# Attention layer between two expert layers: seven stages over all tiles, or one pipeline over the tiles

**Trace summary.** The page is one execution under the profiler, slowest core; times in us unless marked ns, Lnnn a source line. Parts: engine busy times, 40 slices in busy tenths (PEclk is TensorE's granted clock), DMA queues, the critical chain, the costliest instruction groups (busy, mean ns, idle before and its releaser), DMA issues.

```text
span 2988.7 us, 36720 instructions; the slowest of 8 cores (2940.1 to 2988.7 us)
## 1 busy us (share of the span) xinstructions
PE 1905.8 (64%) x11939; PEld 1007.0 (34%) x12088; DVE 884.1 (30%) x1465; ACT 1028.1 (34%) x1675; POOL 672.7 (23%) x613
## 2 busy tenths in 40 slices
PE   2368878875084898997016656666632689999900
PEld 1134334442042454553013223333312345555500
DVE  1034344342410122222444641111124222222235
ACT  1234544553031233332253124444442233333313
POOL 2011121111120121222920002212225212212173
PEclk9699999998597999999558988888865799999955
DMA  9953323312499777766521220000023487887654
GB/s 169 155 104 79 75 68 79 88 45 63 84 181 253 198 190 172 184 186 198 172 71 19 21 34 1 1 1 1 1 71 88 104 204 177 201 188 188 171 197 176
DMA packets 100658, 348.29 MB, mean 117 GB/s; under 512 B 36431, under 2 KB 37919, under 8 KB 94330
## 3 DMA queue, kind: packets, MB, share of 16 engines
q0 software_dynamic: 54368, 204.98, 34.8%
q1 hardware_dynamic: 46108, 140.97, 12.7%
HBM read 530.47 MB, written 110.20 MB: 214 GB/s over the span
## 4 chain that ended last, share of the span: by engine, by line
PE 46%; issue 12%; DMA 12%; ACT 10%; POOL 9%; DVE 7%; SPq 2%; another core or an unknown queue 1%; ACTq 0%; DVEq 0%; POOLq 0%
PE ps L1276 9%; PE ps L1260 7%; PE ps L1264 7%; DMA pc_hg<-hx,pc_hidx 5%; PE ps L869 4%; PE ps L506 3%; PE ps L810 3%; PE ps L1650 3%; ACT pd_PT L1591 3%; DMA pb_wa<-ada_w 3%; PE ps L1667 3%; PE ps L1689 2%; SPq L1052 2%; ACT pc_hv L1181 2%; POOL pc1r_h L1102 1%
## 5 line engine op out<-in xcount | busy, mean ns | idle before, releaser
L1276 PE MATMUL ps<-pc_W,pc_AT 128*128 128x512 bf16 x1219 | 305.0, 385 | 50.3 <-ACT pc_y L1199 37.7
L1260 PE MATMUL ps<-pc_hv,pc_W 128*128 128x384 bf16 x1696 | 313.2, 328 | 10.5 <-DVE pc_AT L1427 5.3
L1264 PE MATMUL ps<-pc_hv,pc_W 128*128 128x384 bf16 x1696 | 313.3, 328 | 0.0
L810 PE MATMUL ps<-pb_wi,pb_hT 128*128 128x512 bf16 x1115 | 265.4, 386 | 2.3 <-issue 0.4
L1427 DVE TENSOR_TENSOR pc_AT<-ps,pc_sg 128x384 bf16<-128x384 f32 x212 | 118.3, 558 | 481.1 <-PE ps L1264 401.7
L1191 ACT ACTIVATE pc_sg<-ps 128x384 bf16<-128x384 f32 x212 | 104.1, 491 | 430.8 <-PE ps L1260 391.7
L1591 ACT ACTIVATE pd_PT<-ps 128x512 bf16<-128x512 f32 x312 | 162.8, 604 | 226.2 <-PE ps L1689 203.7
L1434 DVE COPY pc_y<-ps 128x512 f32<-128x512 f32 x159 | 110.0, 692 | 397.1 <-PE ps L1276 359.3
L1260 PEld LDWEIGHTS ps<-pc_hv,pc_W 128*128 128x128 bf16 x1696 | 166.2, 98 | 128.6 <-issue 15.3
L1181 ACT ACTIVATE pc_hv<-ps 128x1024 bf16<-128x1024 bf16 x159 | 156.4, 1022 | 150.3 <-PE ps L506 147.0
L1264 PEld LDWEIGHTS ps<-pc_hv,pc_W 128*128 128x128 bf16 x1696 | 167.0, 98 | 111.9 <-issue 3.6
(11 more groups left out here) (287 smaller groups left out, 2479.0 us busy)
## 6 DMA issues: line engine op xcount, KB each, us to landing
pc_W<-wall POOLq DMA_DIRECT2D x32, 3072.0 KB
yd<-pc_y SPq DMA_DIRECT2D x159, 512.0 KB
pb_wa<-ada_w POOLq DMA_DIRECT2D x48, 512.0 KB, 5.8
xd<-pb_x SPq DMA_DIRECT2D x18, 512.0 KB, 2.6
x_sb<-xd SPq DMA_DIRECT2D x18, 512.0 KB, 36.9
pb_x<-x SPq DMA_DIRECT2D x16, 512.0 KB, 5.2
pb_wi<-a_w_in POOLq DMA_DIRECT2D x8, 1024.0 KB, 62.0
out<-pf_ob SPq DMA_DIRECT2D x16, 512.0 KB, 2.7
```

The costliest lines, as they stand in the source:

```text
L810: mm = e.matmul(K.ps[n % 2][:, :], B.hT[i % 2][:, kk, :], B.wi[:, c, kk, :], start=(kk == 0), stop=(kk == 7))
L1260: mm = e.matmul(K.ps[c % 2][:, 0:VROWS], w[:, o:o + 128], hv[:, kk, :], start=(kk == 0), stop=(kk == 7))
L1264: mm = e.matmul(K.ps[2 + c % 2][:, 0:VROWS], w[:, o:o + 128], hv[:, kk, :], start=(kk == 0), stop=(kk == 7))
L1276: mm = e.matmul(K.ps[6 + half][:, :], at[:, f, t * 128:(t + 1) * 128], w[:, o:o + 512], start=(f == 0), stop=(f == 3))
```

**Timings so far.**

- time, median of 3 runs (lowest to highest): 3032.53 us (3004.36 to 3174.64)
- the profiled execution: its own time: 2990.26 us
- its span, slowest core; all cores: 2988.7 us; 2940.1 to 2988.7 us
- busy: PE, ACT, DVE, POOL: 1905.8, 1028.1, 884.1, 672.7 us
- chain that ended last, by engine: PE 46%, issue 12%, DMA 12%, ACT 10%, POOL 9%, DVE 7%
- mean granted TensorE clock, by core: 0.859 to 0.865 of full speed

**Task.**

```python
# layer 0: x = x + g1 * chunk_gmlp(...); the context likewise; then, over both:
out = moe(concat([hc2, h2]), ...)                 # sum over 2 chosen experts of gate * y
x = x + g2 * out[:, n_ctx:];  cx = cx + cg2 * out[:, :n_ctx]
# layer 1
h  = modulate(rmsnorm(x, norm1_g), sh1, sc1)      # and hc from cx
q, k, v = split(h @ w_qkv)                        # 16 query heads, 4 key heads of 64; kc, vc from hc
q, k = apply_rope(q), apply_rope(k)               # not the context's
p = softmax([sink, q kc / 8, q k / 8 where |i - j| <= 128])
x = x + g1 * ((p @ [vc, v]) @ w_o)
h2 = modulate(rmsnorm(x, norm2_g), sh2, sc2)
x = x + g2 * moe(h2, ...)                         # its router: sigmoid(h2 @ w_router)
return rmsnorm(x, final_g)
```

**Modification.** Everything between layer 0's last visit and layer 1's routing becomes one loop of 25 turns. In turn n a tile is gathered and summed (n + 3), squared and normed (n + 2), transposed (n + 1), projected to q, k and v and rotated (n), scored and weighted (n - 2), projected by w_o and added to x (n - 3), and normed again with its logits (n - 4). x is no longer kept in SBUF: a tile is read from DRAM, stored after the attention, and read again during layer 1's visits. q and k are projected with the tokens on the partitions, rotated by DVE with strided operands, and then transposed by PE; there is no permutation matmul. Scores use the 64 rows of a head, two heads side by side, instead of queries padded with zeros to 128 rows. Five kinds of work share three PSUM banks in turn (`bank_turns`). At the end the sum of experts and the final norm are one loop. The weights and rows of the attention are loaded during layer 0's last visits. The weights of layer 1's first three visits are requested before its routing.

```diff
--- before.py
+++ after.py
...
     load(1)
+    load(2)
     e.wait_ge(*M.route_dve(ROUTED))
...
+        if M.layer == 0 and v >= 16:
+            load_attn_weights(K, e, v - 16)
...
+def bank_turns():
+    out = []
+    for n in range(FIRST, LAST + 1):
+        if is_tile(n + 1):
+            out.append(("h", n + 1))
+        if is_x(n):
+            out += [("q0", n), ("q1", n)]
+        if is_tile(n):
+            out.append(("kv", n))
+        if is_x(n - 3):
+            out += [("ot", n - 3), ("y0", n - 3), ("y1", n - 3)]
+        if is_x(n):
+            out.append(("tq", n))
+        if is_tile(n):
+            out.append(("tk", n))
+        if is_x(n - 4):
+            out += [("h2", n - 4), ("lg", n - 4)]
+    return out
...
+def turn_bank(kind, t):
+    return 5 + BANK_TURN[kind, t] % 3
...
 def pool_attn(K, e):
...
+        e.wait_ge(*T.yz_dve(t + 1))
+        yw = T.yw[t % 2]
+        e.tensor_tensor(out=yw[:], in0=yw[:], in1=(T.cg2 if t < 2 else T.g2)[:], op=ALU.mult).then_inc(T.yg_pool.sem, 1)
...
+        e.tensor_tensor(out=T.x[t % 8][:], in0=T.x[t % 8][:], in1=yw[:], op=ALU.add).then_inc(T.x2_pool.sem, 1)
...
 def act_attn(K, e):
...
+        e.activation(out=T.PT[r % 2][:, :, 2 * j:2 * j + w, :].rearrange("p r k q -> p r (k q)"),
+                     in_=K.P[:, 2 * (s % 2):2 * (s % 2) + 2, 0:w * 256], func=AF.Exp, scale=0.125).then_inc(T.p_act.sem, 1)
...
+            e.activation(out=T.st[:, k, :], in_=T.st[:, k, :], func=AF.Sqrt, bias=K.eps[:, 0:1]).then_inc(T.root_act.sem, 1)
...
 def pe_attn(K, e):
...
+            for r in range(2):
+                h = slice(64 * r, 64 * r + 64)
+                mm = e.matmul(K.P[:, 2 * (s % 2) + r, c], k_at(T, kt)[h, g, :],
+                              T.qT[t % 3][h, 2 * g:2 * g + 2, :].rearrange("p a q -> p (a q)"), start=(m is None), stop=True)
...
 def dve_attn(K, e):
...
+        e.tensor_tensor(out=t1.rearrange("p (h d) -> p h d", d=64), in0=src.rearrange("p (h d) -> p h d", d=64), in1=cos,
+                        op=ALU.mult).then_inc(T.t1_dve.sem, 1)
+        s4 = src.rearrange("p (h a s f) -> p h a s f", a=2, s=2, f=16)
+        d4 = t2.rearrange("p (h a s f) -> p h a s f", a=2, s=2, f=16)
+        sin = T.sin[:, b, :].rearrange("p (a s f) -> p a s f", a=2, s=2)
+        for s in range(2):
+            i = e.tensor_tensor(out=d4[:, :, :, s, :], in0=s4[:, :, :, 1 - s, :],
+                                in1=sin[:, :, s, :].unsqueeze(1).to_broadcast([128, heads, 2, 16]), op=ALU.mult)
...
 def act_final(K, e):
...
+    for i in range(17):
+        if i < 16:
...
+            e.activation(out=Fn.yw[i % 3][:], in_=Fn.ya[i % 4][:], func=AF.Copy, scale=K.gate[:, 0, i:i + 1]).then_inc(Fn.yw_act, 1)
         if i >= 1:
...
+            e.activation(out=Fn.junk[:], in_=Fn.x[j][:], func=AF.Square, accum_out=Fn.ss[:, j:j + 1]).then_inc(Fn.sq_act, 1)
...
+            e.activation(out=Fn.ss[:, j:j + 1], in_=Fn.ss[:, j:j + 1], func=AF.Sqrt, scale=1.0 / D, bias=K.eps[:, 0:1]).then_inc(Fn.root_act, 1)
```

More of the change, by code:

```diff
@@ L153, in declare @@
     declare_attn(K, nc)
[L155 to L167, removed]
+    declare_final(K, nc)
 def declare_gmlp(K, nc, sm):
@@ L326, in declare_moe @@
     M.none = R.t("none", [128, 3 * MAXV], F32)
[L328 to L346, removed]
+    T, NV = len(M.tiles), M.NV
     M.tab_in = signal(K, "c_tab_in", 16)
     M.utri_in = signal(K, "c_utri_in", 16)
[L349 to L359, removed]
     M.sig_act = signal(K, "c_sig_act", 1)
@@ L1036, in sp_moe @@
     e.dma_start(out=M.rtab[:], in_=I.rtab).then_inc(M.tab_in.sem, 16)
-    if M.layer == 1:
-        e.dma_start(out=M.gm[:], in_=mod_row(K, 1, 4, 0)).then_inc(M.row_in.sem, 16)
-        e.dma_start(out=M.sh[:], in_=mod_row(K, 1, 3, 0)).then_inc(M.row_in.sem, 16)
-        for i, t in enumerate(M.tiles):
-            e.wait_ge(*M.h2_pool(i + 1))
-            e.dma_start(out=K.hx[t * 128:(t + 1) * 128, :], in_=M.h2[i % 4][:]).then_inc(M.hx_out[i % 4].sem, 16)
     for v, (kind, i) in enumerate(M.visits):
@@ L1049, in sp_moe, with after_visits @@
             e.dma_start(out=K.yd[r0 + t * 128:r0 + (t + 1) * 128, :], in_=M.y[q % 4][:]).then_inc(M.y_out[q % 4].sem, 16)
-        if M.layer == 0 and v == 2:
-            for t in M.tiles:
-                e.dma_start(out=K.x[:, t, :], in_=K.xd[t * 128:(t + 1) * 128, :]).then_inc(K.x_in, 16)
-    e.wait_ge(*M.down_pe(6 * M.NV))
-    all_weights(M, e)
-    for who in range(whos(M)):
-        e.dma_start(out=M.g2row[:, who, :], in_=mod_row(K, M.layer, 5, who)).then_inc(M.g2_in.sem, 16)
+        if M.layer == 0:
+            if v >= 12:
+                load_attn_row(K, e, v - 12)
+        else:
+            load_final_row(K, e, v)
 def wait_weights(M, e, v):
     e.wait_ge(*M.w_in[v % SLOTS](16 * (v // SLOTS) + 16))
-def all_weights(M, e):
+def after_visits(K, e, M):
+    e.wait_ge(*M.down_pe(6 * M.NV))
+    e.wait_ge(*M.y_act(3 * M.NV))
+    e.wait_ge(*M.y_dve(3 * M.NV))
     for v in range(M.NV - SLOTS, M.NV):
         wait_weights(M, e, v)
+    for q in range(4):
+        e.wait_ge(*M.y_out[q](16 * len(range(q, 3 * M.NV, 4))))
 def pool_moe(K, e, M):
@@ new lines, with turn_left @@
+BANK_TURNS = bank_turns()
+BANK_TURN = {key: i for i, key in enumerate(BANK_TURNS)}
+def turn_bank(kind, t):
+    return 5 + BANK_TURN[kind, t] % 3
+def turn_left(T, kind, t):
+    b = t - 2
+    return {"h": T.hT_act(t + 1), "q0": T.t2_dve(3 * b + 1), "q1": T.t2_dve(3 * b + 2),
+            "kv": T.v_dve(t + 1), "ot": T.oT_dve(b + 1), "y0": T.tmp_dve(2 * b + 1),
+            "y1": T.tmp_dve(2 * b + 2), "tq": T.qT_act(b + 1), "tk": T.kT_dve(t + 1),
+            "h2": T.h2T_act(b + 1), "lg": T.lg_dve(b + 1)}[kind]
@@ L1463, in sp_attn, with key_tiles, steps, step_at @@
+def key_tiles(t):
+    return [(0, None), (1, None)] + [(t + d, {-1: 0, 0: None, 1: 1}[d]) for d in (-1, 0, 1) if is_x(t + d)]
+def steps(t):
+    return (len(key_tiles(t)) + 1) // 2
+def step_at(t, g, j):
+    return sum(4 * steps(u) for u in range(2, t)) + g * steps(t) + j
+def k_at(T, t):
+    return T.kT[t if t < 2 else 2 + (t - 2) % 4]
+def v_at(T, t, g):
+    return T.v[:, t if t < 2 else 2 + (t - 2) % 5, g, :]
 def sp_attn(K, e):
     T, I = K.T, K.I
-    after_moe(K, e, K.M[0])
-    e.dma_start(out=T.cosT[:], in_=I.rope[0]).then_inc(T.rope_in.sem, 16)
@@ new lines, in sp_attn, with load_x @@
+    after_visits(K, e, K.M[0])
+    def load_x(t):
+        e.dma_start(out=T.x[t % 8][:], in_=K.xd[t * 128:(t + 1) * 128, :]).then_inc(T.x_in[t % 8].sem, 16)
+    load_x(0)
+    e.dma_start(out=T.cg2[:], in_=mod_row(K, 0, 5, 1)).then_inc(T.crow_in.sem, 16)
+    load_x(1)
+    e.dma_start(out=T.cgm1[:], in_=mod_row(K, 1, 1, 1)).then_inc(T.crow_in.sem, 16)
+    e.dma_start(out=T.csh1[:], in_=mod_row(K, 1, 0, 1)).then_inc(T.crow_in.sem, 16)
+    for t in range(2, 8):
+        load_x(t)
+    e.dma_start(out=T.maskf[:], in_=I.mask).then_inc(T.mask_in.sem, 16)
@@ new lines, in sp_attn @@
+    e.dma_start(out=T.esink[:], in_=I.sink_bc).then_inc(T.sink_in.sem, 16)
+    for n in range(FIRST, LAST + 1):
+        t = n - 4
+        if is_x(t):
+            e.wait_ge(*T.h2_pool(t - 1))
+            e.dma_start(out=K.hx[t * 128:(t + 1) * 128, :], in_=T.h2[t % 2][:]).then_inc(T.hx_out[t % 2].sem, 16)
+        if 8 <= n + 4 < NT:
+            if is_x(t):
+                e.wait_ge(*T.hm2_dve(t - 1))
+                e.wait_ge(*T.x3_out[t % 2](16 * ((t - 2) // 2) + 16))
+            else:
+                e.wait_ge(*T.hm1_dve(t + 1))
+            load_x(n + 4)
+        t = n - 3
+        if is_x(t):
+            e.wait_ge(*T.x3_pool(t - 1))
+            e.dma_start(out=K.xd[t * 128:(t + 1) * 128, :], in_=T.x[t % 8][:]).then_inc(T.x3_out[t % 2].sem, 16)
@@ new lines, with load_attn_row, load_attn_weights @@
+ATTN_ROWS = ((0, 5), (1, 1), (1, 0), (1, 2), (1, 4), (1, 3))
+def load_attn_row(K, e, n):
+    T = K.T
+    if n < 2:
+        e.dma_start(out=(T.cos, T.sin)[n][:], in_=K.I.rope[n]).then_inc(T.rope_in.sem, 16)
+    elif n < 8:
+        layer, vec = ATTN_ROWS[n - 2]
+        row = (T.g2, T.gm1, T.sh1, T.g1, T.gm2, T.sh2)[n - 2]
+        e.dma_start(out=row[:], in_=mod_row(K, layer, vec, 0)).then_inc(T.rows_in.sem, 16)
+def load_attn_weights(K, e, n):
+    T = K.T
+    if n < 4:
+        e.dma_start(out=T.wqkv[:, 2 * n:2 * n + 2, :], in_=pcf(K.I.b_w_qkv[n * 256:(n + 1) * 256, :])).then_inc(T.wqkv_in.sem, 16)
+    elif n < 6:
+        h = n - 4
+        e.dma_start(out=T.wo[:, 4 * h:4 * h + 4, :], in_=pcf(K.I.b_w_o[h * 512:(h + 1) * 512, :])).then_inc(T.wo_in.sem, 16)
@@ new lines, in act_attn, with square, weigh, leave @@
+def act_attn(K, e):
+    T, M = K.T, K.M[0]
+    after_visits(K, e, M)
+    last = None
+    def square(t, col, done, n):
+        nonlocal last
+        if last is not None:
+            e.wait_ge(*last)
+        e.activation(out=T.junk[:], in_=T.x[t % 8][:], func=AF.Square, scale=1.0 / 32.0, accum_out=col).then_inc(done.sem, 1)
+        last = done(n)
+    def weigh(t):
+        i = ORDER.index(t)
```

(275 more changed lines are left out.)

888 lines of the change are left out of this document (324 added, 564 removed).

**Forecast.** No engine was taken to bound the stretch between layers; its stages wait for one another. Gains of 363 us there and about 35 at the end made 3032 - 398 = 2634, predicted as 2635 us, 2550 to 2740 in 8 of 10 cases.

**After the run.** The edit saved 11.9% of the run time.

The kernel takes 2642.74 us (median of 4 runs) against 3018.45 us before (4 runs): a ratio of 0.8808, 95% interval 0.8773 to 0.8843. The profiled execution took 2639.63 us, the span of its slowest core (core 3) is 2638.1 us. Some executions of either kernel (3174.64 us before, 2726.57 after) ran in a slower state, in which cores show a lower granted clock; the medians count them and the ratio does not.

What follows compares the result with a forecast made beforehand.

Steps and rivals of the forecast that it cites:

- The way to the other side: Layer 0 to layer 1: PE and ACT take turns, 943 us in place of 888, kernel about 3052; chance of slower 0.01.
- 24.4 and 20.5 us: Loop between layers: PE's and ACT's times per turn if they take turns instead of overlapping, in each of 21 turns.
- with waits: Full turn of the loop: 27 us, from PE's about 23 us a tile, ACT's about 19, and waits between them.
- 525 us for the stretch: Last expert of layer 0 to layer 1's routing: 525 us in place of 888, a gain of 363.
- filling and draining: Ends of the loop between layers: some 95 us, beside about 16 full turns giving 430 us.
- 18 less than before for the rotation: PE's work between layers: 439 us lose 18 for the rotation matmuls, about 23 us for each of 18 tiles.
- a gain of 35 us: Kernel's end: norm and store, 43 us alone on the path, run under the sum of experts, gaining about 35 us.
- whose pace on POOL stays: Kernel's end: the sum of experts on POOL keeps its pace with norm and store running under it.
- 398: Whole kernel: total gain in us, from the stretch between layers (363) and the end (about 35).

**Why the prediction was right.**

**The main cause.** The kernel is faster because seven stages that waited for one another now run at once on different engines. From layer 0's last expert result to layer 1's routing, core 3 went from 889 to 539 us while ACT, DVE and POOL worked nearly as long as before (317, 256 and 262 us). With the same instructions ordered stage by stage within each turn, the stretch took 1065 us and the kernel 3174.5 us; up to 110 us of that are PE's matmuls, which took longer at the lower granted clock there (480 us at 0.65 against 370 at 0.83). The strongest other reading, that the operations became cheaper, holds for a part: the kernel before with the cheaper operations, its stages kept and the rotation left unfinished, took 751 us for the stretch and 2865.6 us in all, against 3000.9 us for the kernel before on that chip. That accounts for some 135 us. The stretch is 212 us shorter still in the pipeline; of these the earlier loading of the attention's weights explains some 17 us by the trace of the kernel before (transfers of 4.4 and 12.3 us in its chain of waits). The rest goes to the overlap: with it taken away, in the run ordered by stage, the gain was gone.

**The way to the other side.** The prediction's rival was that the fixed order on each engine and the three shared PSUM banks make PE and ACT take turns, 943 us for the stretch. They did not: in 200 us of full turns PE worked 165 us and ACT 144, so both were at work at once for at least 109. The rival's 24.4 and 20.5 us also still held the rotation's work, which the change takes out.

**The pipeline's turn.** The prediction gave PE about 23 us of work in a turn, ACT 19, and put the turn at 27 us "with waits". The trace has 22.3 and 19.5 us (165 and 144 of 200 us, times 27.1) and a turn of 27.1 us. It predicted 525 us for the stretch; it is 539, since filling and draining took about 105 us (539 - 16 x 27.1) where 95 were put. Over the whole stretch the work of PE was put too high: 421 us, 18 less than before for the rotation, where it measured 370. With the cheaper operations alone it was 399 us at the same granted clock of 0.77, mostly since the scores on 64 rows also fell, from 105.5 to 68.7 us, a saving that the sum left out. The 4 us between PE's work and the turn were a guess, so the turn's exact size is in part luck. The runs show what stands in them: the turn is a path through all four engines, and ACT's two table loads, which the prediction counted only as work of ACT, lie on it. Without them a turn took 23.9 us and the kernel 2597.2 us, and PE was then at work for 183 of 200 us. The Trainium skill's "ScalarE: Activation LUTs", section "What ACT_TABLE_LOAD costs", puts a switch of table set at about 1283 ns for the load and 1380 ns for a drain. The trace agrees on the load (1283 ns) and shows no drain: in the turn at 1609 us the root starts 0.02 us after its load and the exponential 0.02 us after the next, and ACT stood idle for 0.12 us ahead of the first. Two switches a turn were worth at least 3.2 us here; the page's sum would be 5.3 us, and no run shows more than the 3.2, as PE was then the limit.

**The end.** Predicted was a gain of 35 us, with the norm and the stores under the sum of experts and POOL's pace kept at 5.9 us a tile; on core 3 the end fell from 142 to 121 us. The wrong step is "whose pace on POOL stays": it became 6.7 us (POOL's product starts at 2556.68 and, seven turns on, at 2603.44), and 16 turns that are 0.8 us longer make 13 of the 15 us that are missing. POOL's product takes 2.35 us of a turn in both kernels. Its two gather instructions took 2.07 and 0.99 us in a turn before and take 1.84 and 2.04 now. In these turns each of the long gathers starts in the middle of an operation of DVE and ends 0.9 us after it. Before, only the first did (2880.13 to 2882.20, beside DVE's addition of x from 2880.08 to 2881.31); now the final scaling fills DVE's idle time, and both do (2585.91 to 2587.75 beside a scaling that ends at 2586.84, 2588.02 to 2590.06 beside an addition from 2587.96 to 2589.17). The scaling itself, formerly run after POOL's work, takes DVE 3.50 us on the mean in place of 1.29. With the scaling moved to ACT the gather instructions took 1.07 and 1.04 us on the mean, where the kernel before has 1.79 and 1.07 and the changed one 1.58 and 1.70, so the two engines did hold each other up; but the end gained only 1.8 us, as it then hung on ACT and DVE. The Trainium skill's "SBUF — State Buffer", section "Who interferes with whom", says that DVE and GpSimd share one pair of ports, held for a whole instruction, and that a DVE operation with two inputs in SBUF contends with a GpSimd instruction that reads SBUF. The 3.50 us against 1.29 and the gathers' lengths fit that; no run here looked at the ports themselves.

**What the prediction left out.** It gave the expert visits no change. On core 3 layer 1's took 16 us more and layer 0's 13 us more. Of the former, the reading back of x costs most: with those 16 transfers left out they fell from 524 to 511 us (508 before). For layer 0's, the loads of the attention's weights during its last visits are the likely cause: by the median of the eight cores these visits took 555 us before, 570 in the changed kernel, and 553 in the run with the cheaper operations and the stages kept, which does not load there. No run left out these loads alone.

**The sum.** On core 3 the pieces are -350 (stretch), -20 (end), +16 and +13 (visits) and +4 before them: -337 us. The spans of the slowest cores fell by 350.6 us, from 2988.7 to 2638.1, where the prediction had 398: it was too large by 47. It was taken from the median of 3032.5 us, which lies 42 us above the profiled execution (2990.3), and so 2635 came out close to the measured 2642.7. The mechanism was right and the turn came out as sized; the nearness of the last figure is in part luck.

**What to carry to other kernels.**

Where no engine is busy for much more than half of a stretch of stages, add up each engine's work over the whole stretch, with the operations of the new kernel: the largest sum is what a pipeline can at best come down to. Waits and the fill need a term of their own; here the pipelined time lay 46% above PE's work (539 against 370 us). Then follow the chain of waits through one turn: what lay on that path (here two table loads, 2.6 us of 27) cost its whole length though its engine had idle time, and reordering one engine moved the wait to another without shortening the turn. Work that is put beside other work can slow it: here DVE beside POOL, and reads of x beside expert weights.

**What the runs showed that had not been expected.**

Two engines' operations can be much slower side by side than alone. DVE's product of a row with a scalar and a gain took 1.29 us by itself in the kernel before and 3.50 us beside POOL's products and gathers; POOL's gather instructions took about 1.0 us when they started as DVE was idle or just ending an operation, and 1.8 to 2.1 us when they started with DVE in the middle of one. And taking 2.6 us of table loads a turn off ACT, which was busy for 72% of the time, took 3.2 us off each turn.
